# Gate chain of the first head in token layout, and own query products of 264 columns

**Trace summary.** The page is one execution under the profiler, slowest core; times in us unless marked ns, Lnnn a source line. Parts: engine busy times, 40 slices in busy tenths (PEclk is TensorE's granted clock), DMA queues, the critical chain, the costliest instruction groups (busy, mean ns, idle before and its releaser), DMA issues.

```text
span 1285.1 us, 16285 instructions; the slowest of 8 cores (1266.2 to 1285.1 us)
## 1 busy us (share of the span) xinstructions
PE 1158.4 (90%) x5952; PEld 964.2 (75%) x5952; DVE 789.0 (61%) x1968; ACT 504.9 (39%) x887; POOL 418.2 (33%) x320
## 2 busy tenths in 40 slices
PE   5376786699999999999999999999999999998796
PEld 3354565687888788888888888888888888887574
DVE  3898976945855585558545852385238623861567
ACT  6676562132424242325232423242324232421645
POOL 1212132421354134412451244124412441242334
PEclk9798897789999999999999999999999999997889
DMA  8989712232144215421443132114211321145464
GB/s 279 319 271 310 262 49 85 91 107 82 48 150 141 90 42 155 140 91 42 144 143 99 42 123 83 49 42 124 82 48 43 123 83 48 43 122 174 150 228 153
DMA packets 61041, 157.48 MB, mean 123 GB/s; under 512 B 7305, under 2 KB 7305, under 8 KB 55457
## 3 DMA queue, kind: packets, MB, share of 16 engines
q1 hardware_dynamic: 60962, 156.44, 37.9%
HBM read 155.30 MB, written 1.12 MB: 122 GB/s over the span
## 4 chain that ended last, share of the span: by engine, by line
PE 72%; DVE 15%; ACT 5%; DMA 5%; issue 2%; POOL 1%; SPq 0%; ACTq 0%; DVEq 0%; POOLq 0%
PE ps L653 47%; PE ps L700 5%; DVE ada L1186 4%; DMA own_raw<-in_w_own 2%; PE ps L697 2%; PE ps L754 2%; PE ps L740 2%; DMA ada<-in_w_mod 2%; PE ps L826 1%; PE ps L750 1%; DVE small L1382 1%; DVE wo_lo L1508 1%; PE ps L814 1%; PE ps L627 1%; PE ps L848 1%
## 5 line engine op out<-in xcount | busy, mean ns | idle before, releaser
L653 PE MATMUL ps<-h_hi,wr_hi 128*128 128x512 f32 x1008 | 342.0, 421 | 36.1 <-DVE h_lo L1199 30.6
L653 PE MATMUL ps<-h_lo,wr_hi 128*128 128x512 f32 x1008 | 318.5, 398 | 0.0
L653 PE MATMUL ps<-h_hi,wr_lo 128*128 128x512 f32 x1008 | 315.4, 394 | 0.0
L567 POOL TENSOR_TENSOR wr_lo<-w_raw,wr_hi 128x512 fp32r<-128x512 f32 x120 | 163.5, 1363 | 454.2 <-ACT wr_hi L914 454.2
L572 POOL TENSOR_TENSOR own_lo<-own_raw,own_hi 128x512 fp32r<-128x512 f32 x128 | 172.0, 1350 | 249.8 <-ACT own_hi L922 249.7
L653 PEld LDWEIGHTS ps<-h_hi,wr_hi 128*128 128x128 f32 x1008 | 176.4, 193 | 70.3 <-issue 51.3
L653 PEld LDWEIGHTS ps<-h_hi,wr_lo 128*128 128x128 f32 x1008 | 192.0, 191 | 44.1
L653 PEld LDWEIGHTS ps<-h_lo,wr_hi 128*128 128x128 f32 x1008 | 192.4, 191 | 43.0
L922 ACT ACTIVATE own_hi<-own_raw 128x512 fp32r<-128x512 f32 x128 | 80.8, 632 | 301.0 <-DMA own_raw<-in_w_own 300.7
L914 ACT ACTIVATE wr_hi<-w_raw 128x512 fp32r<-128x512 f32 x120 | 74.7, 624 | 88.1 <-DMA w_raw<-in_w_main 87.9
L1020 ACT ACTIVATE small<-ps 128x128 f32<-128x128 f32 x64 | 17.7, 277 | 204.5 <-PE ps L769 204.5
(11 more groups left out here) (242 smaller groups left out, 1913.5 us busy)
## 6 DMA issues: line engine op xcount, KB each, us to landing
ada<-in_w_mod SPq DMA_DIRECT2D x32, 1024.0 KB, 14.5
own_raw<-in_w_own SPq DMA_DIRECT2D x128, 256.0 KB, 2.9
w_raw<-in_w_main SPq DMA_DIRECT2D x126, 256.0 KB, 2.5
mixed<-in_w_gate SPq DMA_DIRECT2D x64, 256.0 KB, 3.3
wo_raw<-in_w_out SPq DMA_DIRECT2D x32, 512.0 KB, 5.2
x_rows<-in_x_all SPq DMA_DIRECT2D x8, 1024.0 KB, 16.4
rows_bc<-rows_scratch SPq DMA_DIRECT2D x16, 512.0 KB, 4.4
own_raw<-in_w_main SPq DMA_DIRECT2D x6, 256.0 KB, 10.4
```

What stands on the lines that cost most here:

```text
L567: pool.tensor_tensor(wr_lo[:, i % 4, :, :], w_raw[:, i % 4, :, :], wr_hi[:, i % 4, :, :].bitcast(F32), ALU.subtract).then_inc(w_lo, 1)
L653: mm = pe.matmul(half(to, g), w, half(h[:, kt, :], g), start=(kt == 0 and n == 0), stop=(kt == KT - 1 and n == 2))
```

**Old kernel.**

- time, median of 3 runs: 1283.66 us (1280.74 to 1305.72)
- profiled execution, its own time: 1286.86 us
- its span on the slowest core (core 5): 1285.1 us
- spans of the 8 cores: 1266.2 to 1285.1 us
- granted TensorE clock, mean of the 8 cores' values: 0.954 to 0.965
- busy: TensorE / VectorE / ScalarE / GpSimd: 90% / 61% / 39% / 33% of the span
- chain that ended last: PE 72%, DVE 15%, ACT 5%, DMA 5%

**Computes.**

```python
h = rmsnorm(x, norm_g) * (1 + scale) + shift        # scale, shift, gate from c @ w_ada
p = h @ w_in
fq, fk, fv, fz, ff, gq, gk, gv, gz, ga, gb = split_cols(p)   # ff, ga, gb: 8 columns each
# branch A: attention with a cumulative forget bias
F = cumsum(log_sigmoid(ff + b_f), axis=1)
logits = qh @ kh.T * HD**-0.5 + (F[q] - F[k])       # causal, softmax, @ v
# branch B: gated delta rule in chunks
q, k, v = silu(causal_depthwise_conv(concat(gq, gk, gv), conv_w))   # 4 taps
beta = sigmoid(gb)
g = -exp(A_log) * softplus(ga + dt_bias)
gc = cumsum(g within a chunk)                       # decay = exp(gc[i] - gc[j])
u, w = triangular_solve(I + strict(kb @ k.T * decay), [vb, kb * exp(gc)])
# then a scan over the chunks for the output o
out = rmsnorm(x + gate * (concat(fox_o * silu(fz), rmsnorm(gdn_o) * silu(gz)) @ w_out), final_g)
```

**Change tried.** Gates. Before, the 24 gate rows lie on 96 partitions with 1024 tokens along the row; all elementwise steps work on 96x1024, running sums are made by scans along the row, and the result is turned to columns by eight transposes at slot 14 of head 0. After, TensorE turns the biased logits at slot 0 (24 rows to 128 tokens x 24 x 8 blocks = 192 columns), the elementwise steps work on 128x192, and the running sums are products with a triangular matrix of ones (`upto`) at slot 5, as columns into `mD` and as rows into `mAB`. The rows are stored to DRAM from slot 7, where before it was slot 15. The sigmoid's division is a reciprocal in place of a second exponential.

Placement of head 0's chain. Its steps 0 to 3 stand at slot 12 (16 before), the solve at 14 (19), step 15 at 23 (25), and the four doubling steps at 28, 29, 30, 31 (26 and 27, two in each). The attention's key norm of head 0 stands four slots later.

Own query. `h_lo` and `h_hi` lie in one tile, so the high weights of the query multiply high and low input in one product of 2 x 132 = 264 columns, into two stretches of PSUM, and the low weights make a second product of 132 columns onto the stretch of the low input. VectorE adds the two stretches into `q_raw`, from which the convolution reads; ScalarE copies one stretch there first.

```diff
-        h_lo = sb("h_lo", [P, KT, SEQ], F32R, main)
-        h_hi = sb("h_hi", [P, KT, SEQ], F32R, main)
+        lo_hi = sb("lo_hi", [P, 2, KT * SEQ + 16 * P + 3 * HALF], F32R, main)
+        h_lo, h_hi = (lo_hi[:, i, 0:KT * SEQ].rearrange("p (k s) -> p k s", k=KT) for i in range(2))
...
-            return {16: (0, 1, 2, 3), 18: (17, 4, 5, 6), 19: range(7, 15), 25: (15,), 26: (18, 19), 27: (20, 21),
-                    28: (22, 23)}.get(slot, (slot - 5,) if slot > 28 else ())
+            return {12: (0, 1, 2, 3), 13: (17, 4, 5, 6), 14: range(7, 15), 23: (15,), 28: (18,), 29: (19,), 30: (20,),
+                    31: (21,), 32: (22, 23), 33: (24,), 34: (25, 26), 35: (27,), 36: (28, 29), 37: (30,),
+                    38: (31, 32), 39: (33,), 40: (34, 35)}.get(slot, (slot - 5,) if slot > 40 else ())
+        def k_late(m):
+            return 0 if m else 4
...
-                for n, (w, h) in enumerate(((hi, h_hi), (hi, h_lo), (lo, h_hi))):
-                    pe.matmul(to[:, 0:P + HALO], w[:, 0:P], h[:, kt, OWN0 - HALO:SEQ], start=(kt == 0 and n == 0),
-                              stop=(kt == KT - 1 and n == 2))
+                own_q = lo_hi[:, :, kt * SEQ + OWN0 - HALO:(kt + 1) * SEQ]
+                pe.matmul(to[:, 0:2 * (P + HALO)], hi[:, 0:P], own_q, start=(kt == 0), stop=False)
+                pe.matmul(to[:, P + HALO:2 * (P + HALO)], lo[:, 0:P], h_hi[:, kt, OWN0 - HALO:SEQ], start=False,
+                          stop=(kt == KT - 1))
...
-                    if m == 0 and slot == GATES_SLOT:
+                    if m == 0 and slot == GATES_TURN:
                         pe.wait_ge(consts, CONSTS)
-                        pe.wait_ge(gates_dve, GATES_ROWS)
+                        pe.wait_ge(gates_act, 1)
                         for j in range(NB):
-                            mm = pe.transpose(blk(mAB, j)[:, 0:96], blk(g_u[0:96, :], j), ident[0:96, 0:96])
+                            mm = pe.transpose(gate_in[:, j * GATES:(j + 1) * GATES], blk(g_u[0:GATES, :], j),
+                                              ident[0:GATES, 0:GATES])
+                        mm.then_inc(gates_turned, 1)
+                    if m == 0 and slot == GATES_SUM:
+                        pe.wait_ge(dve_consts, 8)
+                        pe.wait_ge(gates_dve, 2 + 6 + 2)
+                        pe.matmul(mD[:, 0:H * NB], upto[:, :], gate_log[:, :, 32:32 + H], start=True, stop=True)
+                        for j in range(NB):
+                            mm = pe.matmul(blk(mAB, j)[0:32 + H, :], gate_log[:, j, 0:32 + H], upto[:, :],
+                                           start=True, stop=True)
                         mm.then_inc(gates_turned, 1)
...
+            def gates_logs():
+
+                act.activation(a_exp, a_exp, ACT.Exp).then_inc(gates_act, 1)
+                act.wait_ge(gates_turned, 1)
+                act.activation(gate_part(0), gate_in, ACT.Abs).then_inc(gates_act, 1)
+                act.wait_ge(gates_act, 3)
+                act.activation(gate_part(0), gate_part(0), ACT.Exp, scale=-1.0).then_inc(gates_act, 1)
                 act.preload_act_table_set("natural_log")
                 act.wait_ge(gates_dve, 3)
-                act.activation(kdec[rows, :], gv[rows, :], ACT.Ln).then_inc(gates_act, 1)
-                act.wait_ge(gates_act, 5)
-                act.wait_ge(gates_dve, 4)
-                act.activation(gv[rows, :], kdec[rows, :], ACT.Exp, scale=-1.0).then_inc(gates_act, 1)
+                act.activation(gate_part(2), gate_part(1), ACT.Ln).then_inc(gates_log, 1)
...
+            def decay_rows():
+                act.wait_ge(gates_turned, 2)
+                act.activation(g_u[32:32 + H, :], mAB[32:32 + H, :], ACT.Copy).then_inc(gates_act, 1)
...
+            def gates_sums():
+
+                dve.wait_ge(gates_turned, 2)
+                dve.tensor_copy(gcol[:, :, 0:NB], mD[:, 0:H * NB].rearrange("p (j h) -> p h j", j=NB))\
+                    .then_inc(gates_cols, 1)
...
+                step(dve.tensor_tensor(blocks(g_u[0:H, :]), fox_sums, begins.unsqueeze(2).to_broadcast([H, NB, P]),
                                        ALU.add))
-                for j in range(NB):
-                    g = blk(g_u[32:32 + H, :], j)
-                    step(dve.tensor_tensor_scan(g, ones[32:32 + H, 0:1].to_broadcast([H, P]), g, 0.0,
-                                                ALU.mult, ALU.add))
...
+                    dve.wait_ge(q_raw_lo, m + 1)
+                    dve.tensor_tensor(q_raw[:, :], to[:, P + HALO:2 * (P + HALO)], q_raw[:, :], ALU.add)\
+                        .then_inc(q_raw_sum, 1)
```

More of the change, by code:

```diff
@@ L171, in hybrid_block, with gate_part, gate_kind @@
         gzT, fzT = zT[:, 0, :], zT[:, 1, :]
+        GATES = 3 * H
+        def gate_part(i):
+            return gv[:, i * GATES * NB:(i + 1) * GATES * NB]
+        def gate_kind(i, s):
+            return gate_part(i).rearrange("p (j c) -> p j c", j=NB)[:, :, s * H:(s + 1) * H]
+        gate_in = mC[:, 0:GATES * NB]
+        gate_log = kdec[:, 0:64 * NB].rearrange("p (j c) -> p j c", j=NB)
         gate_piece = [flat(mixed[:, H // 2:H, :]), flat(mixed[:, H + H // 2:2 * H, :])]
@@ L278, in hybrid_block @@
         own_out = sem("own_out")
+        q_raw_lo = sem("q_raw_lo")
+        q_raw_sum = sem("q_raw_sum")
         q_first = sem("q_first")
@@ L484, in chain_loads @@
             def chain_loads(m, slot):
-                if m == 0 and slot == 15:
-                    sp.wait_ge(gates_dve, GATES_ROWS)
+                if m == 0 and slot == GATES_STORE:
+                    sp.wait_ge(gates_dve, GATES_DVE)
+                    sp.wait_ge(gates_act, GATES_ACT)
                     sp.dma_start(rows_dram[1], g_u[0:H, :]).then_inc(rows_stored, 16)
@@ L786, in fox @@
             def fox(m, slot):
-                if slot == 28:
+                if slot == 28 + k_late(m):
                     pe.wait_ge(fox_sq, m + 1)
@@ L968, in silu_conv, with gates_first @@
                 act.activation(t, t, ACT.Silu).then_inc(conv_silu, 1)
-            def gates_rows():
-                rows = slice(0, 96)
+            def gates_first():
+                rows = slice(0, GATES)
                 act.wait_ge(begin_used, BEGIN - 1)
@@ L1100, in _ @@
                         silu_conv(0, 0)
-                    if slot == GATES_SLOT and m == 0:
-                        beta_cols()
                     if slot == (7 if m else 4):
@@ L1105, in _ @@
                         log_exp_tables()
+                    if m == 0 and slot == GATES_SUM:
+                        beta_cols()
+                        decay_rows()
                     if m < H - 1:
@@ L1235, in conv_tap_of, with gates @@
                                          op0=ALU.mult, op1=ALU.add).then_inc(conv_tap, 1)
-            def gates_rows():
-                rows = slice(0, 96)
-                r, e, w, ln = g_u[rows, :], g_nt[rows, :], gv[rows, :], kdec[rows, :]
+            def gates():
+                e, w, ln, r = (gate_part(i) for i in range(4))
+                inverse = e
                 done = [2]
@@ L1257, in gates_rows @@
[L1257 to L1263, removed]
@@ L1273, in gates_rows @@
[L1273 to L1277, removed]
+                step(dve.scalar_tensor_tensor(out=r, in0=w, scalar=-1.0, in1=e, op0=ALU.add, op1=ALU.subtract))
+                step(dve.reciprocal(inverse, w))
+                step(dve.scalar_tensor_tensor(out=r, in0=r, scalar=-1.0, in1=inverse, op0=ALU.mult, op1=ALU.mult))
@@ new lines, in gates @@
+                dve.wait_ge(gates_log, 1)
+                step(dve.tensor_tensor(ln, ln, r, ALU.add))
+                step(dve.scalar_tensor_tensor(out=r, in0=gate_in, scalar=0.0, in1=ln, op0=ALU.max, op1=ALU.add))
+                assert done[0] == 2 + 6
+                dve.memset(kdec[:, 0:64 * NB], 0.0).then_inc(gates_zero, 1)
+                dve.wait_ge(gates_zero, 1)
+                dve.tensor_tensor(gate_log[:, :, 0:H], gate_kind(3, 0),
+                                  valid_sb[:, :].unsqueeze(2).to_broadcast([P, NB, H]), ALU.mult).then_inc(gates_dve, 1)
@@ L1463, in fox @@
                     dve.tensor_tensor(f_s, fk[:, :], fk[:, :], ALU.mult).then_inc(fox_sq, 1)
-                if slot == 30:
+                if slot == 30 + k_late(m):
                     dve.wait_ge(fox_norm, 2 * m + 2)
@@ L1525, in _ @@
                         conv_tap_of(m + 1, 0, slot - 48)
-                    if m == 0 and slot == 4:
-                        gates_rows()
+                    if m == 0 and slot == TAPS:
+                        gates()
+                    if m == 0 and slot == GATES_SUM:
+                        gates_sums()
                     first = slot == 2 * KT
```

102 lines of the change are left out of this document (57 added, 45 removed).

**Forecast.** TensorE was taken to bound the kernel (90% busy, 72% of the chain that ended last). From 1283.7 us, 12 us for own steps and 20 us for head 0 came off: about 1252 us, range 1238 to 1267 us.

**Effect.** The kernel needs nearly the same time, 0.41% less.

Over 20 runs of each kernel the time went from 1284.3 to 1279.1 us. The ratio after to before is 0.9959, with a 95% interval of 0.994 to 0.9978: a gain of 5 us, clear of noise, where 32 us had been forecast.

A forecast was written before the change was run, and what follows sets the result against it.

The forecast's parts named there:

- 12 us for the own query: Own steps, all heads: 128 steps lose about 0.11 us each, 14 us; later own data may give back 2 us.
- 20 us for head 0: Head 0: 10 us less waiting, 8 us less from time at the low clock, 2 us from slots 28 to 31.
- the four doubling steps at slots 28 to 31 as 2 us of gain: Head 0, slots 28 to 31: they give VectorE time between the doubling steps, 2 us more gain.
- The broadcast's arrival, estimated 17 us earlier: Head 0, VectorE's gate chain: on 192 columns without scans the broadcast lands at about 188 us instead of 205.2 us.
- The solve behind it keeps its length.: Head 0, solve behind the broadcast: unchanged length, so the first doubling step can start near 233 us.
- the transposes of v: Head 0, slot 13: some 4 us of new TensorE waiting ahead of these transposes.
- Waiting and the clock: 10 us and 8 us: Head 0, TensorE: of 18 us of waiting 10 go, and some 8 us of over 12 us at the low clock.
- The two waits named: Head 0, TensorE before: 7.73 us before the gate transposes and 10.15 us before the first doubling step.
- The rival in the prediction: Two stretches stream no faster, VectorE's dense steps (head 0, slots 28-44) stall TensorE, extra copy and sum: near 1286 us; within 2%: 0.31.

**Why the prediction was wrong.**

The prediction added up two parts: 12 us for the own query and 20 us for head 0. The kernel became 5 us shorter (6.1 us by the median of its cores). Between slots 4 and 42, which hold the chain of head 0, it won 3.9 us, and in the six heads behind it 2.9 us. (Own query and own weights: those of the core's own 128 rows. The tail of head 0's chain: its doubling steps, the scan, and beside them the attention's key norm.)

**The main cause: the new places of head 0's tail and the new own product stand in each other's way.** The prediction counted the four doubling steps at slots 28 to 31 as 2 us of gain, because VectorE would have time between them, and added that to the own query's gain as if the two were independent. The sign was wrong. With the doubling steps and the attention's key norm put back at their old slots and everything else of the change kept, the kernel took 1269.4 us and the median of its 8 cores' spans was 1259.7 us, 7.0 ± 0.9 us less than the change; head 0 ended 6.8 us ahead of the kernel before instead of 3.4 us. With the old own product in both, three products of 132 columns, the same move of the tail changes nothing in the whole (1267.6 us by the median of cores 0 to 5 either way) and costs head 0 2.1 us instead of 6.0 us (length of its slots 4 to 42, same cores). With no step of head 0 moved and the old own product, the new layout of the gates alone took 6.7 us off the median of the cores' spans, as much as the whole change (6.1 us).

This accounts for 7 of the 27 us that are missing: with the tail in its old places 13 us came, by the median of the cores' spans. The other 19 or so lie in the terms below, which were set too high: the solve's end 8.5 us earlier instead of 17, the clock 0.7 us instead of 8, and the waits for own weights.

What costs in head 0 is the stretch behind the doubling steps. The new own product needs one more sum by VectorE, and ScalarE's own query block waits for that sum: 2.2 us on the slowest core. The key norm, four slots late, falls behind that block and keeps TensorE from slot 34's transposes for 1.64 us; with the old own product the norm is as late and TensorE does not wait for it. Put late alone, with the doubling steps in their old slots, the norm made TensorE wait 3.68 us there and cost head 0 4.2 us. The scan, four slots late, must catch up by pairs of steps in one slot, and a pair has a VectorE operation between its two products: with the norm's wait taken away by a swap in ScalarE's queue, TensorE waited 2.86 us at the first pair in place of the change's 1.50 + 1.64 us, and head 0 won only 0.6 to 2.4 us back. Each of the two waits by itself keeps most of the loss. The doubling steps late with the norm in its old slot was not tried, so how much is theirs alone stays open.

**The broadcast's arrival, estimated 17 us earlier.** It came 12.8 us earlier. The elementwise steps are short on 192 columns, but the estimate named neither the sums on TensorE nor the last step of 1.21 us on 8 rows; a reciprocal took 1.35 us, and two steps took 1.09 and 1.29 us, each stretched beside a GpSimd subtraction. The way through DRAM took 7.5 us from there, where it had been 6.4 us.

**"The solve behind it keeps its length."** It did not. By the median of the cores the time from the arrival to the solve's start grew from 17.3 to 19.2 us and the solve from 24.5 to 27.1 us, so the first doubling step was ready 8.5 us earlier (247.2 to 238.8 us), not 17. That is about what head 0 could win, and with the tail in its old places it does: it ended 6.8 us ahead, 8.6 us counted from slot 4. Beginning the chain at slot 12 instead of 16 brought at most 2 us of it, since the chain then waits for the broadcast: TensorE stood 5.73 us at the transposes of v where 4 us had been forecast.

**Waiting and the clock: 10 us and 8 us.** The two waits named did shrink from 17.9 to 2.2 us on the slowest core, but with 5.73 us at v, 2.50 us for own weights and the tail's string the sum over head 0 went only from 26.8 to 23.3 us there; by the median of the cores TensorE stood 4.8 us less between slots 4 and 42. The clock's 8 us were too much from the start: 12 us at half the clock hold at most 6 us that full clock could give back. The granted clock was 0.60 from 240 to 250 us and 0.50 from 250 to 260 us, as low as before. Elsewhere it was higher, but there TensorE had mostly been standing still: what the lower level cost it while busy fell by 0.7 us (11.7 to 10.9 us). The layout alone, in the old slots, brought that down by 3.2 us.

**The own query: 14 us less 2.** The step itself was sized nearly right: a step went from 2.24 to 2.15 us, 0.09 us where 0.11 had been forecast, or 8.6 us over heads 1 to 6. That later own weights would take back only 2 us was mis-sized, and what they take back depends on the rest. On cores 0 to 5, four pairs of kernels that differ by the product alone gained over heads 1 to 6, each uncertain by about 2 us:

```
                                                gain    wait for own weights
added to the kernel before                      4.5     2.2 -> 4.0
new gates, new places of the tail               3.8     2.2 -> 6.0
the same, key norm ahead of the own block       6.7     4.0 -> 5.3
new gates, old tail                             8.7     4.2 -> 3.0
```

Where the product brought its full 8.6 us, TensorE waited less for own weights than without it; where it brought less, it waited longer, and that makes up about half of the missing part or more. Added to the kernel before, the product moved the median of the cores' spans by 2.3 us and the time by nothing that can be measured; with the tail in its old places, by 9.8 us. Why the weights come late (three buffers, refilled by DMA, ScalarE and GpSimd in turn) was argued and not tried.

The rival in the prediction named VectorE's dense steps between slots 28 and 44 as a place where TensorE might wait, and the extra copy and sum as a cost. It does wait there, some 5 us; the rival's time of 1286 us was too high, since the product streams faster than two, and the gates' gain outweighs the waits.

Open: kernels with the new gates and the old own product lost 1.4 to 3.1 us over heads 1 to 6, where they have the same work as before. About 4 of the 7.0 us that the old places of the tail are worth fall in those heads too. A shift of the engines against each other in the own steps would do it, but no run here shows it.

**What to carry to other kernels.**

A wait in front of a serial chain can be worth more than the slots gained by moving the work behind it: here 8 us of waiting in one place cost less than the same work spread so late that it had to be caught up in pairs. Before moving steps to hide a wait, follow what stands behind them in each engine's queue to the point where the order is the old one again, and compare the start of a slot beyond that point, not the size of the wait. Do not add up two changes that put work into the same slots: here one cost nothing in the whole without the other and 7 to 8 us with it. And a part that shortens TensorE's share of a step by 4% brings that only where TensorE does not wait longer for the step's weights.

**What the hardware showed.**

**One short VectorE operation is stretched by each GpSimd subtraction.** In the solve 116 VectorE operations of 0.2 us follow each other. GpSimd's timeline and then VectorE's, in the kernel after:

```profile
212.34 1.28 POOL L588 TENSOR_TENSOR lo_hi<-w_raw,lo_hi 128x512 fp32r<-128x512 f32 x1
215.63 1.29 POOL L593 TENSOR_TENSOR lo_hi<-own_raw,lo_hi 128x512 fp32r<-128x512 f32 x1 [2.01 <-ACT lo_hi L955]
```

```profile
212.20 0.19 DVE L1435 TENSOR_TENSOR small<-small 128x30 f32<-128x30 f32 x1
212.42 1.25 DVE L1429 TENSOR_TENSOR small<-g_nt,small 128x29 f32<-128x29 f32 x1
213.71 0.19 DVE L1435 TENSOR_TENSOR small<-small 128x29 f32<-128x29 f32 x1
...
215.70 1.35 DVE L1429 TENSOR_TENSOR small<-g_nt,small 128x24 f32<-128x24 f32 x2
```

An operation of 0.19 us takes 1.25 us and ends with GpSimd's. In this solve there were 12 such operations, all 12 of them beside a GpSimd subtraction (11 or 12 on the other cores); before there were 10 of 10 on every core. The two more, at about 1.06 us each, are 2.1 of the 2.6 us by which the solve grew. That more subtractions fall into it because it runs earlier is what the two traces show side by side; no run moved the solve alone. The Trainium skill, in "SBUF — State Buffer", section "Who interferes with whom", says that a VectorE instruction with two SBUF inputs contends with a GpSimd instruction that reads SBUF, over a pair of ports that is an exclusive lock, and that the order of issue decides who blocks. The trace agrees: the GpSimd subtraction began at 212.34 us, the VectorE operation at 212.42 us, and it lasted until the subtraction was done.

**A product of 264 columns can cost what one of 132 does.** In the own step the 264-column product takes 0.12 us up to the start of the next, where the three of 132 columns took 0.06, 0.11 and 0.12 us before, at full clock.

**Ln, Exp and Silu in turn load a table each.** Of 1.28 us each, one such load stood ahead of each of the late norm's two activations, and none when the norm ran ahead of the Silu. The Trainium skill, in "ScalarE: Activation LUTs", section "Table sets: the hidden batching unit", lists a set that holds both exp and ln. The trace agrees where the norm runs ahead: the kernel had preloaded that set, and Ln and Exp followed each other with no load between them (268.15 to 268.18 us).
